# A hybrid decoder layer: engine order placed under other durations, a second load order, and down-projection tiles finished in halves

### What does this kernel compute?

```python
h = rmsnorm(x, g_pre)                                  # x: (8, 2048, 1024) float32
q, k, v, lx, lg = split(h @ w_in)                      # 1792 columns
attn = sliding_window_attention(q, k, v, sinks)        # window 128, blocks of 128
lru = rg_lru(causal_dwconv(lx)) * gelu(lg)             # scan over positions
x = x + rmsnorm(concat(rmsnorm(attn), rmsnorm(lru)) @ w_out)
f = causal_dwconv(rmsnorm(x) @ w_up)                   # width 3, 5632 channels
gate, val = split(f)
x = x + rmsnorm((gelu(gate) * val) @ w_down)           # w_down: 2816 x 1024
```

### What does the change do?

It has five parts.

1. The scheduler's durations differ: small constants of ScalarE, VectorE and GpSimd operations, a surcharge for VectorE work that overlaps a long GpSimd operation, and a slower TensorE after gaps. Its loop of 48 compared passes is replaced by 13 passes with listed seeds, each applied to the one before, with jitter in a window of the schedule.
2. The x^T pieces of block 1 are no longer gated by weight groups. They are recorded behind the first four weight groups, and the ten others and the small matrices wait for them. The small parameter load goes behind the first x^T piece. The load of w_out waits for the twelfth weight group too.
3. A down tile is finished in halves of 512 columns: two Squares into two columns, a multiplication by the gain, one fused multiply and add, and one store for each half.
4. The factor of a down tile of the second half (t from 8) is computed by ScalarE as exp(-0.5 ln(.)), that of the first half by three GpSimd operations.
5. In the up units the copy of the last two columns is grouped with the convolution's first tap on ScalarE.

```diff
-DMA_RATE = 300e3
+DMA_RATE = 330e3
+COLD = 3.4
...
-    NPASS = 48
-    SPREAD = 2.0
...
+    PASSES = (60025, 60026, 60041, 60049, 60059, 60082, 60122, 60124, 60131, 60145, 60167, 60193, 60361,)
...
+    def jitter(self, ls, key):
+
+        ops = self.ops
+        rng = np.random.RandomState(key)
+        sp = (0.5, 1.0, 2.0, 4.0)[rng.randint(4)]
+        w0, w = rng.uniform(-60.0, 480.0), (40.0, 120.0, 700.0)[rng.randint(3)]
+        jit = rng.uniform(-sp, sp, len(ops))
+        return [(o.prio - 1e4 if o.is_dma else ls[i] + (jit[i] if w0 <= ls[i] < w0 + w else 0.0), i)
+                for i, o in enumerate(ops)]
...
+        best = self.place([(o.prio, o.idx) for o in ops])
+        for key in self.PASSES:
+            best = self.place(self.jitter(self.latest(best), key))
...
+            if e == "dve" and dur > 0.4 and port[0] <= t < port[1] - 0.2:
+                dur += 0.25 * (port[1] - t)
+            if e == "pool" and not o.is_dma and dur >= 1.2:
+                port = (t, t + dur)
+            if e == "pe":
+                if t - pe_end > 2.0:
+                    cold = min(COLD, cold + 0.8 * (t - pe_end))
+                w = min(2 * dur, cold)
+                dur += w / 2
+                cold -= w
+                pe_end = t + dur
...
+            if b == 0 and q_ == 0:
+                P.dma("sp", pp[:], pp_d[:, :], 114688, writes=[pp.k()], slot="pp")
...
-            P.dma("sp", w32[:], wout_d[:, c, :], 524288, reads=[("gate", 1)], writes=[w32.k()], slot=("wo32", c % 3))
+            P.dma("sp", w32[:], wout_d[:, c, :], 524288, reads=[("gate", 1), wc[WORDER[11]].k()], writes=[w32.k()], slot=("wo32", c % 3))
...
-        m1, r1 = stat(1), stat(1)
-        act(yy[:], y.flat(), AF.Square, y.keys(), [st.k("n1", t), yy.k()], 1024, scale=1.0 / 32, accum=sv(m1))
-        rsqrt(r1, m1, 1, [st.k("n1", t)], st.k("nr", t))
-        stt(yy[:], y.flat(), sv(r1), g2[:, 0, :], ALU.mult, ALU.mult, y.keys() + [st.k("nr", t), g2.k(0)], [yy.k()], 1024)
-        tt("dve", xb[:], xb[:], yy[:], ALU.add, [xb.k(), yy.k()], [xb.k()], 1024)
-        P.dma("sp", out_d[tsl, :], xb[:], 524288, reads=[xb.k()], writes=[("out", t)], slot=("xoo", t % 3))
+        m1, r1 = stat(2), stat(1)
+        for dh in range(2):
+            hs = slice(dh * 512, (dh + 1) * 512)
+            act(yq[:], y.flat(dh, 1), AF.Square, y.keys(dh, 1), [st.k("n1", t, dh), yq.k()], 512, scale=1.0 / 32,
+                accum=sv(m1 + dh))
+            tt("dve", yy[:, hs], y.flat(dh, 1), g2[:, 0, hs], ALU.mult, y.keys(dh, 1) + [g2.k(0)], [yy.k(dh)], 512)
+        if t < 8:
+            ts("pool", sv(m1), sv(m1), EPS, 1.0, ALU.add, ALU.mult, [st.k("n1", t, 0)], [st.k("n1", t, 0)], 1)
+            ts("pool", sv(r1), sv(m1), sv(m1 + 1), 1.0, ALU.add, ALU.mult, [st.k("n1", t, 0), st.k("n1", t, 1)],
+               [st.k("nre", t)], 1)
+            tt("pool", sv(r1), sv(r1), cpw[:, 0:1], ALU.pow, [st.k("nre", t)] + CPW, [st.k("nr", t)], 100)
+        else:
+            act(sv(m1), sv(m1), AF.Identity, [st.k("n1", t, 0), epsc.k()], [st.k("n1", t, 0)], 1, bias=epsc[:, 0:1])
+            act(sv(r1), sv(m1 + 1), AF.Ln, [st.k("n1", t, 0), st.k("n1", t, 1)], [st.k("nre", t)], 1, bias=sv(m1), tset="N")
+            act(sv(r1), sv(r1), AF.Exp, [st.k("nre", t)], [st.k("nr", t)], 1, scale=-0.5, tset="N")
+        for dh in range(2):
+            hs = slice(dh * 512, (dh + 1) * 512)
+            stt(xb[:, hs], yy[:, hs], sv(r1), xb[:, hs], ALU.mult, ALU.add, [yy.k(dh), st.k("nr", t), xb.k()],
+                [xb.k(dh)], 512)
+            P.dma("sp", out_d[tsl, hs], xb[:, hs], 262144, reads=[xb.k(dh)], writes=[("out", t, dh)], slot=("xoo", t % 3, dh))
...
     for n, fc in enumerate(WORDER):
-        at_(0, load_w, fc, [xTb[min(n + 1, 3)].k()])
...
+        wc[fc] = A.alloc("wc", [128, 8, 128], BF16)
+        if n < 4:
+            at_(0, load_w, fc, [xTb[min(n + 1, 3)].k()])
...
+    at_(-95, a_norm, 0)
+    at_(-50, load_xT, 1)
+    for n, fc in enumerate(WORDER):
+        if n >= 4:
+            at_(0, load_w, fc, [xTb[min(n - 4, 3)].k()])
```

More of the change, by code:

```diff
@@ L149, in dma, with prepare @@
                        0.6 if eng == "pool" else 0.1, dma=True, slot=slot, nbytes=nbytes)
-    NPASS = 48
-    SPREAD = 2.0
-    def schedule(self):
+    PASSES = (60025, 60026, 60041, 60049, 60059, 60082, 60122, 60124, 60131, 60145, 60167, 60193, 60361,)
+    def prepare(self):
         ops = self.ops
@@ L161, in schedule @@
                 self.succ[d].append(o.idx)
[L162 to L173, removed]
+    def jitter(self, ls, key):
[6 more added lines that the diff above has]
+                for i, o in enumerate(ops)]
+    def schedule(self):
+        ops = self.ops
+        self.prepare()
+        best = self.place([(o.prio, o.idx) for o in ops])
+        for key in self.PASSES:
+            best = self.place(self.jitter(self.latest(best), key))
         _, order, fins, banks, extra = best
@@ L246, in place @@
         dmat = {"sp": 0.0, "pool": 0.0}
-        SETS = {"T": ("T", None), "N": ("N", None)}
+        port = (0.0, 0.0)
+        cold, pe_end = COLD, 0.0
         def ready(o):
@@ L569, in act @@
         ptr = sum(not isinstance(v, (int, float)) for v in (scale, bias))
-        dur = 0.11 + 0.00083 * n + 0.093 * ptr + (0.19 if accum is not None else 0.0)
+        dur = 0.18 + 0.00083 * n + 0.093 * ptr + (0.19 if accum is not None else 0.0)
         def fn(e):
@@ L579, in tt @@
     def tt(eng, out, in0, in1, op, reads, writes, n, fast=1):
-        dur = 0.14 + n / fast / 960.0 if eng == "dve" else (0.9 if op == ALU.pow else 0.2 + n * 0.0021)
+        dur = 0.175 + n / fast / 960.0 if eng == "dve" else (0.72 if op == ALU.pow else 0.2 + n * 0.0021)
         return P.op(eng, lambda e: e.tensor_tensor(out=AP_(out), in0=AP_(in0), in1=AP_(in1), op=op),
@@ L586, in stt @@
                                                             in1=AP_(in1), op0=op0, op1=op1),
-                    reads, writes, 0.17 + n / 960.0)
+                    reads, writes, 0.205 + n / 960.0)
     def ts(eng, out, in0, s1, s2, op0, op1, reads, writes, n, fast=1):
-        dur = 0.14 + n / fast / 960.0 if eng == "dve" else 0.28 + n * 0.0013
+        dur = 0.175 + n / fast / 960.0 if eng == "dve" else 0.28 + n * 0.0013
         return P.op(eng, lambda e: e.tensor_scalar(out=AP_(out), in0=AP_(in0), scalar1=s1, scalar2=s2,
@@ L594, in cp @@
     def cp(eng, out, in_, reads, writes, n, fast=1):
-        dur = 0.15 + n / fast / 960.0 if eng == "dve" else 0.12 + n * 0.00105
+        dur = 0.18 + n / fast / 960.0 if eng == "dve" else 0.12 + n * 0.00105
         return P.op(eng, lambda e: e.tensor_copy(out=AP_(out), in_=AP_(in_)), reads, writes, dur)
@@ L630, in build_nc @@
     cpw = A.alloc("cpw", [128, 8], F32)
-    st = A.alloc("st", [128, 256], F32)
+    st = A.alloc("st", [128, 288], F32)
     fprev = A.alloc("fprev", [128, 2 * NCP, 2], F32)
@@ L659, in build_nc @@
     dist = A.alloc("dist", [128, 2, 128], F32, top=True)
-    P.dma("sp", pp[:], pp_d[:, :], 114688, writes=[pp.k()], slot="pp")
     load_xT(0)
@@ L708, in stat @@
         stn[0] += n_
-        assert stn[0] <= 256
+        assert stn[0] <= 288
         return a
@@ L726, in load_w @@
     def load_w(fc, gate=()):
-        wc[fc] = A.alloc("wc", [128, 8, 128], BF16)
         P.dma("pool", wc[fc][:], win_d[fc], 524288, reads=gate, writes=[wc[fc].k()], slot=("wc", fc))
@@ L748, in a_norm @@
                 pe([mmi(rb.at(lambda p, j=j: p[:, 0, j * 128:(j + 1) * 128]), onesf[:], dg[:], True, True,
-                        [onesf.k(), dg.k()], rb.keys(), 512)])
+                        [onesf.k(), dg.k()], rb.keys(), 640)])
             hT = d["hT"] = hTb[b % 2]
@@ L765, in a_norm @@
                        PPK + [xTt.k()], [hT.k(c)], 512)
-                pe([mmi(rb.flat(), onesf[:], sq_[:], q_ + cc == 0, q_ + cc == 4, [onesf.k(), sq_.k()], rb.keys(), 2280)])
+                pe([mmi(rb.flat(), onesf[:], sq_[:], q_ + cc == 0, q_ + cc == 4, [onesf.k(), sq_.k()], rb.keys(), 2200)])
         act(rs[:], rb.flat(), AF.Ln, rb.keys() + [epsc.k()], [rs.k()], 512, scale=1.0 / 1024, bias=epsc[:, 0:1], tset="N")
@@ L1138, in f_up @@
             gk = g.keys()
-            act(t_[:], g.flat(), AF.Identity, gk + PPK, [t_.k()], 1024, scale=fw(ch, 2), bias=fb(ch))
+            items = [(lambda e, t_=t_, g=g, ch=ch: e.activation(out=t_[:], in_=g.flat()(), func=AF.Identity,
+                                                                scale=fw(ch, 2), bias=fb(ch)),
+                      tuple(gk + PPK), (t_.k(),), 1.21)]
             if hf == 0:
-                act(fprev[:, ch, :], g.at(lambda p: p[:, 1, 510:512]), AF.Copy, gk, [fprev.k(ch)], 2)
+                items.append((lambda e, g=g, ch=ch: e.activation(
+                    out=fprev[:, ch, :], in_=g.at(lambda p: p[:, 1, 510:512])(), func=AF.Copy, scale=1.0, bias=0.0),
+                    tuple(gk), (fprev.k(ch),), 0.17))
+            P.group("act", items)
             fl = g.flat()
@@ L1174, in g_bufs @@
```

(15 more changed lines are left out.)

### Where does the old version spend its time?

One profiled execution on the slowest core, in us unless ns is written; L12 is line 12 of the kernel. 1 busy time (PEld: TensorE's weight loads), 2 busy tenths in 40 slices (PEclk: granted clock), 3 DMA queues, 4 the chain that ended last, 5 costly groups with the idle time before them and its releaser, 6 DMA issues.

```text
span 801.0 us, 11101 instructions; the slowest of 8 cores (792.1 to 801.0 us)
## 1 busy us (share of the span) xinstructions
PE 709.3 (89%) x3636; PEld 325.4 (41%) x3636; DVE 492.5 (61%) x595; ACT 379.0 (47%) x522; POOL 280.3 (35%) x288
## 2 busy tenths in 40 slices
PE   6888848898898965986998899999999999999995
PEld 2343414443353422442544344444444444444442
DVE  4658866966848777655637774322587877873222
ACT  3185695476564867566535442111354544541111
POOL 4027243523542546234534443100144343421000
PEclk9998977998999989998999999999999999999998
DMA  9978124533641425957599443323454445501421
GB/s 169 180 217 268 62 79 132 118 93 47 139 106 27 80 44 93 172 117 154 70 222 176 113 79 53 106 106 124 113 80 80 77 80 79 81 1 44 141 106 53
DMA packets 25112, 85.67 MB, mean 107 GB/s; under 512 B 3040, under 2 KB 3552, under 8 KB 25056
## 3 DMA queue, kind: packets, MB, share of 16 engines
q0 software_dynamic: 12672, 41.20, 32.5%
q1 hardware_dynamic: 12384, 43.77, 16.6%
HBM read 100.98 MB, written 16.78 MB: 147 GB/s over the span
## 4 chain that ended last, share of the span: by engine, by line
PE 63%; DMA 14%; DVE 7%; ACT 6%; issue 6%; POOL 2%; SPq 0%; POOLq 0%; DVEq 0%; ACTq 0%
PE ps L605 62%; DMA ye<-x 5%; DMA wu<-w_up_r 2%; DMA xT<-xT 2%; DMA wc<-w_in_r 2%; DMA out<-ye 1%; DVE thx L904 1%; ACT L576 1%; DVE xc L585 1%; ACT PT L576 1%; ACT a L576 1%; PE ps L609 1%; DVE tv L585 1%; ACT tha L576 1%; POOL wc L148 1%
## 5 line engine op out<-in xcount | busy, mean ns | idle before, releaser
L605 PE MATMUL ps<-h2T,wu 128*128 128x512 bf16 x1408 | 318.9, 387 | 26.0 <-ACT PT L576 7.0
L605 PEld LDWEIGHTS ps<-h2T,wu 128*128 128x128 bf16 x1408 | 138.3, 99 | 197.3 <-issue 41.5
L581 POOL TENSOR_TENSOR u<-tg,tv 128x1024 bf16<-128x1024 f32 x44 | 105.4, 2396 | 138.1 <-DVE tv L581 68.2
L605 PE MATMUL ps<-wdn,u 128*128 128x512 bf16 x704 | 152.4, 379 | 0.0
L585 DVE SCALAR_TENSOR_TENSOR tv<-ps,pp,tv 128x1023 f32<-128x1023 f32 x88 | 112.7, 1280 | 38.7 <-ACT fprev L576 16.3
L585 DVE SCALAR_TENSOR_TENSOR tg<-ps,pp,tg 128x1023 f32<-128x1023 f32 x88 | 112.6, 1280 | 35.6 <-ACT tg L576 21.4
L605 PE MATMUL ps<-hT,wc 128*128 128x512 bf16 x416 | 98.3, 387 | 9.8 <-DVE lx L581 3.8
L605 PEld LDWEIGHTS ps<-wdn,u 128*128 128x128 bf16 x704 | 68.8, 98 | 83.2
L585 DVE SCALAR_TENSOR_TENSOR yf<-ps,st,g 128x1024 f32<-128x1024 f32 x16 | 20.5, 1284 | 108.4 <-POOL st L581 63.7
L591 POOL TENSOR_SCALAR st<-st 128x1 f32<-128x1 f32 (+1 forms) x50 | 15.8, 316 | 178.0 <-ACT yf L576 125.7
L576 ACT ACTIVATE yf<-ps 128x1024 f32<-128x1024 f32 x16 | 16.4, 1023 | 130.0 <-PE ps L605 130.0
(11 more groups left out here) (113 smaller groups left out, 671.5 us busy)
## 6 DMA issues: line engine op xcount, KB each, us to landing
wu<-w_up_r POOLq DMA_DIRECT2D x44, 512.0 KB, 6.2
xT<-xT SPq DMA_DIRECT2D x16, 512.0 KB, 7.5
ye<-x POOLq DMA_DIRECT2D x16, 512.0 KB, 6.6
out<-ye SPq DMA_DIRECT2D x16, 512.0 KB, 3.3
xf<-out SPq DMA_DIRECT2D x16, 512.0 KB, 4.3
out<-xf SPq DMA_DIRECT2D x16, 512.0 KB, 2.7
wdn<-w_down_r POOLq DMA_DIRECT2D x11, 512.0 KB, 10.2
ye<-w_out_r SPq DMA_DIRECT2D x8, 512.0 KB, 7.9
```

The source lines that it names most:

```text
L581: return P.op(eng, lambda e: e.tensor_tensor(out=AP_(out), in0=AP_(in0), in1=AP_(in1), op=op), reads, writes, dur)
L605: return (lambda e: e.matmul(AP_(out), lhsT=lhsT, rhs=rhs, start=start, stop=stop), tuple(reads), tuple(writes), max(n / 2400.0 + 0.003, 0 ...
```

### How long did it take before?

| what | value |
|---|---|
| time before, median of 3 runs | 801.97 us (799.78 to 809.32) |
| the profiled execution's own time | 802.54 us |
| its span, slowest core (all cores) | 801.0 us (792.1 to 801.0) |
| TensorE matmul busy | 709.3 us, 89% |
| VectorE busy | 492.5 us, 61% |
| ScalarE busy | 379.0 us, 47% |
| GpSimd busy | 280.3 us, 35% |
| mean granted TensorE clock | 0.958 |
| ACT_TABLE_LOAD | 27, of 1283 ns, 34.6 us |

### What was expected?

TensorE has no gap from 500 us; before that it idles 81.9 us, where the order of ScalarE, VectorE and GpSimd sets the end. End 2.5 to 3, loads 2 to 3, order 9: about 14, 802 - 14 = 788 us, range 777 to 799.

### Did it help?

Run time stayed within half a per cent, down by 0.34%.

| | before | after |
|---|---|---|
| median of 11 runs | 800.27 us | 797.26 us |
| lowest run | 797.18 us | 795.30 us |
| ratio after to before | | 0.9966, 95% interval 0.9950 to 0.9981 |
| span of the profiled core | 801.0 us | 795.1 us |
| idle TensorE, 0 to 200 us | 43.0 us | 54.0 us |

The change made the kernel faster by about 3 us, where 14 were forecast.

A forecast was written before the change was run, and what follows sets the result against it.

The forecast's parts named there:

- The end of the last tile: Behind the last matmul: finishing in halves leaves one shorter Square, a shorter factor and shorter VectorE operations; 2.5 to 3 us saved.
- The new order: Before 500 us: the new engine order recovers an eighth of TensorE's 81.9 us idle, some 9 us; the most uncertain term.
- The loads: At 30 to 40 us: block 1 early lets four weight groups serve two blocks, perhaps 2 to 3 us, ScalarE starting sooner.
- its rival: Ten later weight groups delay block 0, the ScalarE-bound stretch starts 5 to 8 us later, order gains nothing: near 804 us.

### Why was the prediction right in its direction and wrong in its size?

The main cause of the measured gain of 3 us is the end of the last down tile. With every other instruction, its order and all loads as before, and only the last of the 16 down tiles finished in halves, the kernel took 797.18 us against 800.18 us; the whole change took 797.26 us against 800.27 us. By the traces the time behind the last matmul was 6.8 us with the last tile alone and 5.9 us in the whole change, so the other parts together brought nothing that can be measured, and perhaps cost up to the 0.9 us between the two.

**The end of the last tile, forecast 2.5 to 3 us: right that it shortens, a little low, and its size in part luck.** The forecast took one Square of 0.6 us where it was 1.02, a factor of 0.8 where it took 1.6, and two VectorE operations of about 0.7 that replace 2.5. These terms add up to 2.3 us and not to 2.5 to 3. Two of them were off and cancelled: the factor (0.59 us) is hidden beside a multiplication by the gain (0.69 us), which the forecast left out, so three VectorE operations and no factor follow the Square. In the trace the time from the last matmul to the end of the span went from 9.8 to 5.9 us. Of these 3.9 us, 2.3 are computation (5.4 to 3.1 us) and 1.6 are the store (4.4 to 2.8 us from the last VectorE operation to the end), for which the forecast had put nothing. Halving works here because only the last tile shows its end: from 500 us on TensorE has no gap, so the same operations of the other tiles are hidden under matmuls.

**The new order, forecast some 9 us: this is the step that failed.** It said that the new order might recover an eighth of the 81.9 us that TensorE idles, and put that at 9 us (an eighth is 10.2). After the change TensorE idles 81.0 us up to 500 us, or an estimated 79 without the gaps that missing records leave. With the order of before untouched and only the last tile changed, another execution idled 76.9 us, so no recovery is to be seen. The step failed because the share was assumed: no row said which wait the new order would end. What an order of this kind is worth was measured with nothing else changed:

| kernel | simulated end | measured | ratio to before |
|---|---|---|---|
| before, seed 1 | 751.4 us | 801.02 us | 1 |
| before, seed 2 | 752.0 us | 794.11 us | 0.9922 (0.9899 to 0.9945) |
| changed, its own list of seeds | 758.9 us | 797.26 us | 0.9966 (0.9950 to 0.9981) |
| changed, another list of seeds | 758.5 us | 804.03 us | 1.0041 (1.0021 to 1.0061) |

Inside each pair only the random numbers of the scheduler differ and the simulated ends agree within 0.6 us, yet the measured times lie 6 to 7 us apart (0.9922 against 1, and 1.0041 against 0.9966). So the scheduler's simulation doesn't resolve differences of that size, and an order sought by it is a draw from a scatter at least that wide. Runs that take the parts of the change apart are draws too: with the old loads back and an order sought anew the changed kernel took 807.55 us, with the old scheduler back 807.97 us, and before with the new durations alone 807.84 us. Each of them is also another order, so these times give no effects of loads or durations that could be added up. They are not pure chance either: the simulation has the first of them 5.2 us behind the changed kernel and the second 10 us behind the kernel before, each under equal durations.

**The loads, forecast 2 to 3 us gained: wrong for the stretch named.** The forecast had TensorE's 2.7 us of idle time between 30 and 40 us go away, because the DMA engines were full there. But in the trace before only 1.05 us of it ended with the landing of weights; the other 1.6 us ended with VectorE, so faster loads could not give 2 to 3 us there. The idle time grew to 3.3 us there, and from 0 to 2.3 us between 20 and 30 us, where its wait ended with VectorE. TensorE waited 4.6 us for weights in two waits where it had been 1.0 us in one. The forecast also had ScalarE get its work sooner, while its rival had the ten later weight groups hold up block 0, so that the stretch limited by ScalarE starts 5 to 8 us later. A late start did happen: the first RG-LRU activation came at 61.3 us and not at 41.0, the first attention probabilities at 93.1 us and not at 79.7, and TensorE idled 54.0 us up to 200 us where it had idled 43.0. It did not end near 804 us, as the rival said, because 11.9 us came back between 200 and 500 us. But the weights are not shown to be the cause. With the old loads put back in the changed kernel, the first RG-LRU activation still came at 61.2 us and TensorE idled 54.9 us up to 200 us; in the kernel before with the new durations alone it was 62.1 us and 53.0 us. With the new loads and the old scheduler it was 58.9 us and 49.3 us. So a late start came with the new durations without the new loads, and with the new loads without the new durations. How much of either half belongs to the loads and how much to the draw of the order stays open. It would need many orders for each way of loading, or one order that suits both.

**What an unlucky order costs** can be read at one wait. The longest wait of TensorE in the changed kernel after the first load is 6.35 us. Its timeline around that wait:

```profile
119.15 1.41 DVE L602 SCALAR_TENSOR_TENSOR hT<-xT,pp,ps 128x512 bf16<-128x512 f32 x2 [2.04 <-PE ps L622]
...
121.65 4.03 DVE L602 SCALAR_TENSOR_TENSOR hT<-xT,pp,ps 128x512 bf16<-128x512 f32 x6
125.60 0.28 DVE L608 TENSOR_SCALAR diag<-ident,st 128x128 f32<-128x128 bf16 x1
...
126.20 1.49 PE L622 MATMUL ps<-etab,ident 128*128 128x512 bf16 x3 [6.35 <-DVE diag L608]
```

These matmuls start the attention scores of the next tile. By the kernel's own list of dependences the last thing on VectorE that they need is not `diag`, which the profile names, but the eighth `hT` operation right ahead of it (done at 125.68 us): it is the last reader of the norm factors in the PSUM bank that the scores were given. The eight `hT` operations take 5.4 us. So the wait comes from which bank was given to whom and from what stands ahead on VectorE, both outcomes of the search. In the kernel before the longest wait after the start was another one, for the attention probabilities (6.4 us). In the changed kernel with the other list of seeds it was again one for `hT` (6.3 us). In the kernel before with seed 2, the fastest of all, no wait after the start was longer than 4.0 us. So such waits do depend on the order, but the simulated end does not tell which order is free of them.

### What carries over to other kernels?

Where the engine that sets the end runs without a gap to its last instruction, shortening the operations behind that instruction pays one for one (3.0 us by the trace and 3.0 us measured, with the last tile alone changed), and they can be costed from rows: count the last store with them. An idle share is no forecast for a reordering. An idle time in one trace is itself uncertain: two executions of one order differed by 5 us. Before an order found by a simulation is credited with a gain, or a part of a change is undone and its order remade, run the same program with two seeds of equal simulated end: here that alone moved the time by 6 to 7 us, twice what the change brought.

### What did the runs show of the hardware?

**The clock.** The stretch from 100 to 140 us, with TensorE busy 19.4 of 40 us, had a granted clock of 0.59 and 0.65 where it is 1.00 from 140 to 200 us. Two rows of one kind of matmul group in the timeline of the changed kernel show what that costs:

```profile
97.28 1.86 PE L622 MATMUL ps<-etab,ident 128*128 128x512 bf16 x4 [2.70 <-DVE at L598]
...
139.53 1.02 PE L622 MATMUL ps<-etab,ident 128*128 128x512 bf16 x4 [1.05 <-DVE lx L613]
```

Four matmuls took 1.86 us where TensorE had just waited 2.70 us in a thinly filled stretch, and 1.02 us at 139.53, soon behind 6.20 us of matmuls. The granted clock is 0.50 from 97.20 to 99.20 us and 1.00 from 139.50 to 140.60 us: the levels of 1.2 and 2.4 GHz. So a busy time measured in a starved stretch overstates the work done, and windows of busy time should be read with their clock. The Trainium skill, page "TensorE: Matmul & The Clock Gate", section "What's actually happening", says that an idle array goes back to 1.2 GHz; these rows agree.

**The table load.** A change of ScalarE's table took 1.31 us in all. From the timeline of the changed kernel:

```profile
98.14 0.19 ACT L593 ACTIVATION_READ_ACCUMULATOR anb<-at 128x1 f32 x1
98.34 1.28 ACT L593 ACT_TABLE_LOAD   x1
99.64 1.09 ACT L593 ACTIVATE gl<-ps 128x512 bf16<-128x512 f32 x2
```

From the end of the instruction before (98.33) to the start of the next activation (99.64) it is 1.31 us. The Trainium skill, page "ScalarE: Activation LUTs", section "What ACT_TABLE_LOAD costs", gives 1283 ns for the load, which the rows show (28 of 1283 ns), and a drain of about 1380 ns more, which does not show here; the measurement decides. So the one load more of the changed kernel (28, from 27) is worth 1.3 us of ScalarE, and no load lies in the chain behind the last matmul.
